# Memory values in four PSUM banks, and squares added on VectorE ahead of the sums

### What is the reference?

```python
def rmsnorm(x, g):
    return x * lax.rsqrt(jnp.mean(x * x, axis=-1, keepdims=True) + EPS) * g

def memory_kv(mem, mem_norm_g, w_k, w_v, k_g):          # mem: 256 x 2048
    mn = rmsnorm(mem, mem_norm_g)
    k = rmsnorm((mn @ w_k).reshape(B, N_MEM, MEM_H, MEM_HD), k_g)
    v = (mn @ w_v).reshape(B, N_MEM, MEM_H, MEM_HD)     # both weights 2048 x 1024
    return k, v

def layer(x, ...):                                      # x: 320 x 2048 in all
    hcat = rmsnorm(x, norm1_g) @ w_in                   # projection and gates
    ...                                                 # three branches, gated and merged
    h = x + merged @ w_out                              # 2048 x 2048
    return h + peer_ffn(rmsnorm(h, norm2_g), ...)       # w_q, then the u and v tables
```

### Which lines change?

The second half of the memory values goes to PSUM banks 2 and 3 instead of 0 and 1 again, its loop is unrolled, and the waits ahead of each half and ahead of the projection are for other events. The squares of four groups of four feature tiles are added up on VectorE as they come, and TensorE then does four matmuls of ones for each norm, where it did sixteen. For the norm of h, squares of pairs of tiles are added into a running sum on VectorE, and the last pair goes to TensorE by itself. The semaphores `sq_added`, `sqh_done` and `sqh_added` are new.

```diff
@@ -641,9 +642,11 @@
 
             def square(n, src, cols):
 
-                if n >= 2:
-                    act.wait_ge(sq_summed, n - 1)
-                A(sq4[:, n % 2, :, 0:cols], src[:, n % 4 * 4:n % 4 * 4 + 4, :], ACT.Square).then_inc(sq_done, 1)
+                if n == 4:
+                    act.wait_ge(sq_summed, 1)
+                elif n % 4 >= 2:
+                    act.wait_ge(sq_added, n - 1 - n // 4)
+                A(sq4[:, min(n % 4, 1), :, 0:cols], src[:, n % 4 * 4:n % 4 * 4 + 4, :], ACT.Square).then_inc(sq_done, 1)
 
             def memory_hi(c):
 
@@ -669,7 +672,7 @@
                     square(2 * t, m_raw, NM)
                     square(2 * t + 1, m_raw, NM)
                 if t == 2:
-                    act.wait_ge(sq_summed, 4)
+                    act.wait_ge(sq_summed, 1)
                     A(rms_m[:, 0, :], ps[:, 2, 0:NM], ACT.Sqrt, bias=EPS, scale=1.0 / D).then_inc(m_root, 1)
                 split_hi(Place(2 * t + 4))
                 if t in (2, 4):
@@ -678,7 +681,7 @@
                     square(t + 2, x_raw, NT)
                     square(t + 3, x_raw, NT)
                 if t == 6:
-                    act.wait_ge(sq_summed, 8)
+                    act.wait_ge(sq_summed, 2)
                     A(rms_x[:, 0, :], ps[:, 3, 0:NT], ACT.Sqrt, bias=EPS, scale=1.0 / D).then_inc(rooted, 2)
                 split_hi(Place(2 * t + 5))
             for r in range(MEMV_BLOCKS):
@@ -747,7 +750,7 @@
                 A(qk_sq[:], hb[:, first:first + HG, :], ACT.Square).then_inc(sq_done, 1)
 
             def root(k):
-                act.wait_ge(sq_summed, 8 + k + 1)
+                act.wait_ge(sq_summed, 2 + k + 1)
                 rows_of, scale, bias = (slice(0, P), 1.0, P * EPS)
                 if k >= 2 * G:
                     rows_of, bias = slice(0, P // 2), MD * EPS
@@ -858,9 +861,9 @@
                     split_hi(Place(OUT0 + 4 + r, (4, i)))
 
                 act.wait_ge(bank_free, i * 2 + taken(OUT_T + 1))
-                act.wait_ge(sq_summed, i + 16)
-                A(sqh[:, 0:2, :], acc[:, bass.ds(i * 2, 2), :], ACT.Square).then_inc(sq_done, 1)
-            act.wait_ge(sq_summed, 24)
+                act.wait_ge(sqh_added, i + 1)
+                A(sqh[:, 2:4, :], acc[:, bass.ds(i * 2, 2), :], ACT.Square).then_inc(sqh_done, 1)
+            act.wait_ge(sq_summed, 2 + 2 * G + 2 + 1)
             A(rms_h[:, 0, :], ps[:, 2, 0:NT], ACT.Sqrt, bias=EPS, scale=1.0 / D).then_inc(rooted, 1)
             for c in range(4):
                 act.wait_ge(normed, 11 + c)
@@ -997,6 +1000,12 @@
                 ended(Place(MEMK0 + 2 * t + 1))
                 TT(mk[:, t, :], ps[:, (0, 1, 6, 7)[t % 4], 0:NM], rms_m[:, 1, :], ALU.mult).then_inc(bank_free, 1)
 
+            def add_squares(n, cols):
+
+                dve.wait_ge(sq_done, n + 1)
+                dve.drain()
+                TT(sq4[:, 0, :, 0:cols], sq4[:, 0, :, 0:cols], sq4[:, 1, :, 0:cols], ALU.add).then_inc(sq_added, 1)
+
             memory_lo(0)
             split_lo(Place(0))
             memory_lo(1)
@@ -1006,6 +1015,10 @@
             split_lo(Place(2))
             split_lo(Place(3))
             for t in range(MEMK_BLOCKS // 2):
+                if t == 1:
+                    add_squares(2, NM)
+                if t == 4:
+                    add_squares(6, NT)
                 split_lo(Place(2 * t + 4))
                 if t == 2:
                     dve.wait_ge(m_root, 1)
@@ -1019,6 +1032,10 @@
                     dve.drain()
                     scale_by_norm(x_raw, x_raw, g1, rms_x, NT, 0, 6)
                 split_lo(Place(2 * t + 5))
+                if t < 2:
+                    add_squares(2 * t + 1, NM)
+                if t in (2, 4):
+                    add_squares(t + 3, NT)
                 if t == 3:
                     dve.wait_ge(r_turned_m, 1)
                     dve.tensor_copy(rms_col[:], strided(ps[:, 5, :], 0, [[P, 2]]))
@@ -1039,7 +1056,7 @@
                     ended(Place(MEMV0 + r))
                     dve.drain()
                     for tt in range(2):
-                        TS(mv[:, tt, 512 * i:512 * (i + 1)], ps[:, tt, :], rms_col[:, tt:tt + 1], None, ALU.mult
+                        TS(mv[:, tt, 512 * i:512 * (i + 1)], ps[:, 2 * i + tt, :], rms_col[:, tt:tt + 1], None, ALU.mult
                            ).then_inc(bank_free, 1)
             dve.wait_ge(const_loaded, 16 * 4)
             dve.memset(ue[:, :, 0:CW - 1], 0.0)
@@ -1391,9 +1408,14 @@
 
 
             dve.wait_ge(acc_loaded, 16)
-            with dve.Fori(0, OUT_BLOCKS // 4) as i:
-                for j in range(2):
-                    add_tiles(Place(OUT0 + 2 * j, (4, i)), i * 2 + j)
+            dve.memset(sqh[:, 0:2, :], 0.0).then_inc(sqh_added, 1)
+            for j in range(2):
+                add_tiles(Place(OUT0 + 2 * j), j)
+            with dve.Fori(1, OUT_BLOCKS // 4) as i:
+                add_tiles(Place(OUT0, (4, i)), i * 2)
+                dve.wait_ge(sqh_done, i)
+                TT(sqh[:, 0:2, :], sqh[:, 0:2, :], sqh[:, 2:4, :], ALU.add).then_inc(sqh_added, 1)
+                add_tiles(Place(OUT0 + 2, (4, i)), i * 2 + 1)
             dve.wait_ge(rooted, 11)
             dve.reciprocal(rms_h[:, 1, :], rms_h[:, 0, :])
             dve.drain()
@@ -1650,10 +1672,9 @@
 
             def sum_squares(n, bank, cols):
 
-                pe.wait_ge(sq_done, n + 1)
+                pe.wait_ge(sq_added, 3 * n + 3)
                 for k in range(4):
-                    last = pe.matmul(ps[:, bank, 0:cols], ones[:], sq4[:, n % 2, k, 0:cols],
-                                     start=n % 4 == 0 and k == 0, stop=n % 4 == 3 and k == 3)
+                    last = pe.matmul(ps[:, bank, 0:cols], ones[:], sq4[:, 0, k, 0:cols], start=k == 0, stop=k == 3)
                 last.then_inc(sq_summed, 1)
 
             for t in range(MEMK_BLOCKS // 2):
@@ -1666,34 +1687,31 @@
                         pe.wait_ge(m_lo_done, 2 * half + 2)
                     stream(n, ps[:, (0, 1, 6, 7)[t % 4], 0:NM], mx_hi, mx_lo, 8 * half, half == 0, half == 1, NM
                            ).then_inc(w_released, 1)
-                if t < 2:
-                    sum_squares(2 * t, 2, NM)
-                    sum_squares(2 * t + 1, 2, NM)
+                if t == 1:
+                    sum_squares(0, 2, NM)
                 if t == 2:
                     pe.wait_ge(m_root, 2)
                     pe.wait_ge(const_loaded, 16 * 4)
                     for tt in range(2):
                         last = pe.transpose(ps[:, 5, tt * P:(tt + 1) * P], rms_m[:, 1, tt * P:(tt + 1) * P], ident[:])
                     last.then_inc(r_turned_m, 1)
-                if t in (3, 5):
-                    sum_squares(t + 1, 3, NT)
-                    sum_squares(t + 2, 3, NT)
-
-            with pe.Fori(0, 2) as i:
-                pe.wait_ge(bank_free, i * 2 + (MEMV_T + 2))
+                if t == 5:
+                    sum_squares(1, 3, NT)
+
+            for i in range(2):
+                pe.wait_ge(*((rooted, 2) if i else (bank_free, taken(MEMV_T - 3))))
                 for r in range(8):
-                    n = Place(MEMV0 + r, (8, i))
+                    n = Place(MEMV0 + 8 * i + r)
                     split_done(n)
                     for kk in range(2):
                         k, w = 2 * r + kk, slice(kk * 512, (kk + 1) * 512)
                         for tt in range(2):
                             t = slice(tt * P, (tt + 1) * P)
-                            last = three(ps[:, tt, :], mx_hi[:, k, t], mx_lo[:, k, t], w_hi[:, r % 4, w],
+                            last = three(ps[:, 2 * i + tt, :], mx_hi[:, k, t], mx_lo[:, k, t], w_hi[:, r % 4, w],
                                          w_lo[:, r % 4, w], k == 0, k == KT - 1)
                     last.then_inc(w_released, 1)
 
             pe.wait_ge(x_lo_half, 1)
-            pe.wait_ge(bank_free, taken(PROJ_T - 1))
             with pe.Fori(0, CT // 2) as i:
                 for j in range(4):
                     project(Place(PROJ0 + 2 * j, (8, i)), Place(PROJ_T - 2 + j, (4, i)), j, xs_hi, xs_lo,
@@ -2004,23 +2022,17 @@
             def out_tile(i, j):
                 project(Place(OUT0 + 2 * j, (4, i)), Place(OUT_T + j, (2, i)), j, xs2_hi, xs2_lo)
 
-            def pair_sums(p, i=None):
-
-                pe.wait_ge(sq_done, p + 17 if i is None else i + (p + 17))
-                for k in range(2):
-                    last = pe.matmul(ps[:, 2, 0:NT], ones[:], sqh[:, k, :], start=i is None and p == 0 and k == 0,
-                                     stop=p == KT // 2 - 1 and k == 1)
-                last.then_inc(sq_summed, 1)
-
             for t in range(4):
                 project(Place(OUT0 + 2 * t), Place(OUT_T + t), t % 2, xs2_hi, xs2_lo, second_half=(merged_lo, KT))
-                if t == 2:
-                    pair_sums(0)
             with pe.Fori(2, KT // 2) as i:
                 out_tile(i, 0)
-                pair_sums(-1, i)
                 out_tile(i, 1)
```

(8 more changed lines are left out.)

### What does the profiler show before the change?

One profiled execution on the slowest core, in us unless ns is written; L12 is line 12 of the kernel. 1 busy time (PEld: TensorE's weight loads), 2 busy tenths in 40 slices (PEclk: granted clock), 3 DMA queues, 4 the chain that ended last, 5 costly groups with the idle time before them and its releaser, 6 DMA issues.

```text
span 3086.9 us, 53949 instructions
## 1 busy us (share of the span) xinstructions
PE 2965.4 (96%) x21028; PEld 2752.1 (89%) x21028; DVE 2005.4 (65%) x2972; ACT 1366.9 (44%) x1842; POOL 251.6 (8%) x279
## 2 busy tenths in 40 slices
PE   8899999899899999998999999999999999999999
PEld 7699999788788889997999999999999878878777
DVE  4536888664332346535799967777765778777775
ACT  4343333363342333333344447777753444444443
POOL 0000000000000001000011111111100101111100
PEclk9999999999899999999999999999999999999999
DMA  5478776258669969775787778888887999999996
GB/s 210 156 276 278 276 275 212 98 179 291 219 215 383 346 242 338 248 263 190 259 298 281 276 285 319 313 315 321 317 306 248 334 339 335 333 340 327 324 326 189
DMA packets 227207, 854.99 MB, mean 277 GB/s; under 512 B 24592, under 2 KB 47136, under 8 KB 205248
## 3 DMA queue, kind: packets, MB, share of 16 engines
q1 hardware_dynamic: 182768, 563.68, 51.9%
q0 software_dynamic: 26528, 245.79, 21.6%
q10 hardware_dynamic: 17712, 42.78, 3.7%
HBM read 800.44 MB, written 139.26 MB: 304 GB/s over the span
## 4 chain that ended last, share of the span: by engine, by line
PE 80%; DVE 7%; DMA 7%; ACT 2%; issue 2%; DVEq 1%; SPq 0%; POOL 0%; ACTq 0%
PE ps L1619 20%; PE ps L1621 19%; PE ps L1620 19%; DMA raw<-in_v_rows 5%; PE ps L2125 5%; PE ps L2127 5%; PE ps L2126 5%; DVE w_lo L967 3%; PE ps L2090 2%; ACT w_hi L640 1%; DMA kv<-in_k_units 1%; PE ps L1811 1%; PE ps L1806 1%; PE ps L1655 1%; DVE rows L1421 0%
## 5 line engine op out<-in xcount | busy, mean ns | idle before, releaser
L967 DVE TENSOR_TENSOR w_lo<-raw,w_hi 128x1024 fp32r<-128x1024 f32 x864 | 1057.2, 1224 | 939.3 <-ACT w_hi L640 931.5
L640 ACT ACTIVATE w_hi<-raw 128x1024 fp32r<-128x1024 f32 x864 | 912.3, 1059 | 1446.2 <-PE ps L1621 1091.3
L1619 PE MATMUL ps<-xs_hi,w_hi 128*128 128x320 f32 (+1 forms) x4544 | 1374.0, 302 | 29.4 <-DVE xs_lo L1405 9.7
L1620 PE MATMUL ps<-xs_lo,w_hi 128*128 128x320 f32 (+1 forms) x4544 | 1355.5, 298 | 0.0
L1621 PE MATMUL ps<-xs_hi,w_lo 128*128 128x320 f32 (+1 forms) x4544 | 1355.3, 298 | 0.0
L1619 PEld LDWEIGHTS ps<-xs_hi,w_hi 128*128 128x128 f32 x4544 | 866.4, 191 | 53.3 <-issue 33.2
L1620 PEld LDWEIGHTS ps<-xs_lo,w_hi 128*128 128x128 f32 x4544 | 866.7, 191 | 0.9
L1621 PEld LDWEIGHTS ps<-xs_hi,w_lo 128*128 128x128 f32 x4544 | 866.1, 191 | 0.0
L2125 PE MATMUL ps<-w_hi,cf_hi 128*128 128x512 f32 x1024 | 405.9, 396 | 13.6 <-DVE cf_lo L1572 13.6
L2127 PE MATMUL ps<-w_hi,cf_lo 128*128 128x512 f32 x1024 | 404.7, 395 | 0.0
L2126 PE MATMUL ps<-w_lo,cf_hi 128*128 128x512 f32 x1024 | 404.4, 395 | 0.0
(11 more groups left out here) (302 smaller groups left out, 1993.5 us busy)
## 6 DMA issues: line engine op xcount, KB each, us to landing
raw<-in_w_u SPq DMA_DIRECT2D x256, 512.0 KB, 4.9
raw<-in_v_rows SPq DMA_DIRECT2D x256, 512.0 KB, 6.7
raw<-in_w_gate_oproj SPq DMA_DIRECT2D x136, 512.0 KB, 5.8
raw<-in_w_proj SPq DMA_DIRECT2D x120, 512.0 KB, 4.7
o_sw_k<-in_sw_k POOLq DMA_DIRECT2D x32, 1020.0 KB, 7.6
o_sw_v<-in_sw_v POOLq DMA_DIRECT2D x32, 1020.0 KB, 7.6
kv<-in_k_units SPq DMA_DIRECT2D x104, 256.0 KB, 6.3
kv<-in_v_units SPq DMA_DIRECT2D x104, 256.0 KB, 7.3
```

The source lines that it names most:

```text
L640: A(w_hi[:, s, :], raw[:, s, :], ACT.Copy).then_inc(hi_done, 1)
L967: TT(w_lo[:, s, :], raw[:, s, :], w_hi[:, s, :].bitcast(F32), ALU.subtract).then_inc(lo_done, 1)
L1619: pe.matmul(out, a_hi, b_hi, start=start, stop=False)
L1620: pe.matmul(out, a_hi, b_lo, start=False, stop=False)
```

### What were the times without the change?

| | before |
|---|---|
| median of three runs | 3081.71 us |
| profiled execution | 3088.71 us |
| its span in the trace | 3086.9 us |
| mean granted TensorE clock | 0.983 |
| TensorE matmuls busy | 2965.4 us (96%) |
| VectorE busy | 2005.4 us (65%) |
| ScalarE busy | 1366.9 us (44%) |
| TensorE's share of the chain that ended last | 80% |
| split of a block, ScalarE (L640), mean | 1059 ns |
| split of a block, VectorE (L967), mean | 1224 ns |

### What was predicted before the run?

TensorE was taken to bound the kernel where the change acts. Memory values 19, first norms 8 and output 6.5 us made 34 us; less 2 us for a lost clock, this gave 3050 us, range 3041 to 3064.

### What happened to the run time?

Change in run time: -0.88%.

The kernel after took 3062.63 us (median of four runs, 3051.78 to 3064.55), against 3087.80 us for the kernel before (four runs, 3079.89 to 3098.51). The ratio is 0.9912, with a 95% interval of 0.9890 to 0.9934: about 0.9% faster, some 27 us by the ratio; the two medians lie 25.2 us apart. The profiled execution took 3061.20 us, with a span of 3059.6 us.

A forecast was written before the change was run, and what follows sets the result against it.

The forecast's parts named there:

- this term: Memory values: TensorE's three halts, 13.4 us, and the low clock behind them, 5.9 us, all go: 19.3 us won.
- The output: Sums of squares of the output norm: four matmuls left of 16, 6.5 us less; VectorE's adds fit beside matmuls.
- The first norms: Norms of the memory and x: 11.6 us of matmuls go, 3.5 us of waiting comes, net 8 us.
- 2 us aside for the clock: Taken off the summed gain for a clock lost after the new wait: 2 us.
- The strongest case for slower: New waits idle TensorE at every sum, clock low behind, old halts move downstream: about 3098 us; chance of slower 0.02.

### Why was the prediction right in direction and size, and where a step failed?

The prediction was 3050 us, in a range of 3041 to 3064 us, 32 us under the 3081.71 us it started from. Measured were 3062.63 us and a ratio of 0.9912 (0.9890 to 0.9934): faster, by 25 us between the medians or 27 us by the ratio, and inside the range. The time lies 12.6 us above the 3050 us for two reasons of about equal size: the kernel before itself measured 3087.80 us this time, 6.1 us more than the start of the forecast, and one of three terms was wrong.

**The main cause: TensorE no longer stops around the memory values.** With that part of the change alone the kernel took 0.9932 of the time before (0.9909 to 0.9955), about 21 us less, and in its trace the first sigmoid of the projection came 18.9 us earlier, while TensorE was busy for 44.80 of 44.80 us at the full clock. The prediction gave this term 19.3 us: 13.4 us of three halts and 5.9 us of low clock behind them. From the end of the keys to the first sigmoid, the kernel before took 158.6 - 77.9 = 80.7 us and the kernel after 140.4 - 79.3 = 61.1 us: 19.6 us. The term was right. Of the two means, a first half that waits for six keys and not for eight gave 5.3 us by itself, and the second half's own banks, with the projection's extra wait gone, 15.2 us, each in one run. The two add up to more than 18.9 us by luck: in the run that gave 15.2 us one halt of 3.4 us was left, and the clock happened to stay at 1.00 behind it, worth about 1.6 us. In the old banks the second half had to wait until VectorE had read the first half's sums out, and VectorE stood behind splits and a 2.73 us subtraction for x, as the chain of the kernel before shows (start us, us, what; the 1.14 us put down to DVEq are a split):

```profile
104.41 1.23 DVE w_lo L967
105.63 2.73 DVE xs_lo L1035
108.37 1.14 DVEq L1040
109.61 1.42 DVE mv L1042 x2
```

On such cases the Trainium skill, "PSUM — Partial Sum Buffer", section "Summary: rules for kernel authors", says that while PSUM is read, matmuls should go to another bank, with semaphores that guard by bank. The trace of the kernel after agrees: VectorE evicted the first half from 105.7 us on, and from 105 to 110 us TensorE was busy for 5.00 of 5.00 us in the other banks:

```profile
105.00:110.00 5.00, 5.00 (x23) 4.07 (x22) 4.32 (x5) 1.65 (x2) 0.00 (x0) 1.00 0.46 145
```

**The output: right, a little low.** Four matmuls in place of sixteen were to give 6.5 us. The stretch from the first add into h to the norm's first scaling shrank from 118.7 to 111.2 us, 7.5 us. This part was not run alone, but the stretch took 111.1 to 111.3 us in all three kernels that have it and 118.7 to 119.4 us in the five that don't. The 1 us more is the end: TensorE's last wait for ScalarE's square shrank from 3.7 to 2.7 us, since two of the last four matmuls now run before that wait ends. The adds on VectorE took 0.82 us each and came 14.1 us apart, not beside 25 us of matmuls as the prediction has it; they fit all the same, and TensorE waited for none of them.

**The first norms: this step failed.** The prediction was: 11.6 us of matmuls go, 3.5 us of waiting come, net 8 us. By itself this part gave nothing (ratio 1.0005, 0.9990 to 1.0020); in the kernel after, the keys end at 79.34 us, 1.4 us later than before. What was saved was as predicted, twelve matmuls in each norm for squares that VectorE now adds. What came was mis-sized: the wait before the memory's sum is 9.0 us. The prediction counted only the split of block 7 and one add. It left out that the first add stands in VectorE's queue behind the splits of blocks 4 and 5 and so starts at 26.53 us, though its squares were done at 19.67 us, that squares and adds share two buffers, so that ScalarE's third square waits for VectorE's first add and its fourth for the second, and that the splits of blocks 6 and 7 stand in ScalarE's queue behind those squares. With buffers of their own for the third and fourth squares, the wait fell to 5.5 us; with the sum put behind the next key tile, whose blocks were ready, it fell to 3.1 us and the first sigmoid came 7.2 us earlier. Behind the wait the clock was low: four matmuls took 3.78 us at a granted clock of 0.50 where 1.7 us were counted, and the next 4.25 us had 0.79, 0.9 us lost. With 0.6 us of wait before the sum of x, and 0.3 us more in that sum (2.42 us where 2.15 us were counted), the books of the keys are: 11.6 - 9.0 - 2.1 - 0.9 - 0.6 - 0.3 = -1.3 us, against the 1.4 us seen. The prediction had set 2 us aside for the clock in its sum, and 3 us were lost.

So the sum was 19.6 + 7.5 - 1.4 = 25.7 us, not 32. The strongest case for slower, that new waits at every sum hold TensorE and keep its clock low, came true at one sum out of three, and there it ate the whole gain of the first norms; the old halts did not move downstream.

### What carries over to other kernels?

A wait on TensorE for another engine to empty a bank costs its own length and, in most of these traces, a stretch at half clock behind it; with a free bank, give the next group that one, and wait only for the tiles that lay there. Before counting matmuls saved by moving a sum to another engine, write down the queue of each engine between the last operand and that sum: with two buffers, square and add take turns, and whatever is queued behind the squares waits with them. Put the sum where the queue has already caught up, behind work that is ready.

### What did the runs show of the hardware that was not expected?

The clock behind a halt of the same kind came out either way. The stretches of the halt before the memory values and of the matmuls behind it, first with the first norms' sums alone, then with other banks and the first wait kept:

```profile
78.50:82.00 3.50, 0.09 (x1) 0.00 (x0) 3.50 (x6) 1.06 (x1) 0.00 (x0) 0.88 0.47 154
82.00:86.60 4.60, 4.55 (x11) 3.59 (x12) 4.54 (x10) 0.00 (x0) 0.00 (x0) 0.50 0.67 224
86.60:90.00 3.40, 3.40 (x14) 2.72 (x13) 1.23 (x1) 1.06 (x1) 0.00 (x0) 0.80 0.00 0
```

```profile
78.65:82.05 3.40, 0.05 (x1) 0.00 (x0) 3.40 (x6) 1.06 (x1) 0.00 (x0) 1.00 0.43 149
82.05:86.60 4.55, 4.52 (x20) 3.68 (x21) 4.55 (x11) 1.06 (x1) 0.00 (x0) 1.00 0.69 238
```

After 3.5 us without work the clock was at its lower level (0.50, 1.2 of 2.4 GHz) in the next 4.6 us and beyond, and 11 matmuls were done in them; after 3.4 us it stayed at 1.00 and 20 were done in 4.55 us. And behind a halt of only 3.1 us, with the memory's sum moved one tile later, it was 0.50. The Trainium skill, "TensorE: Matmul & The Clock Gate", section "Part 1: The HAM clock gate", says that the clock has these two levels, and that where it changes differs from run to run. These traces agree on both: 0.50 in one kernel and 1.00 in another behind nearly the same halt. The price of a short halt in them is therefore its length, with between nothing and some 3 us more (4.60 us at 0.50 and 3.40 us at 0.80 lose 2.3 and 0.7 us). What decides between the two, no run here shows.

The last stage, the same instructions in every kernel here, took 720.6 to 741.2 us. So a change worth 20 us can't be read from two spans.
